# mLSTM value units inside the windowed attention, two score banks, and the merged branches split while the last one is added

## What was changed

The gate unit (`cg`) moves to the units ahead of the attentions. The four value units (`cv`) are computed inside the second attention, 10 steps for one unit: two blocks of one half in each of 8 steps, in two PSUM banks that the scores leave, which now have two banks instead of four; in the ninth step the result is turned, and VectorE copies it in the tenth. The three branches of the gates are unrolled instead of one and a loop over two. `merged` is split into new tiles `m_hi` and `m_lo` (over memory that is free by then, `m_lo` in place) unit by unit while the last branch is added.

```diff
 
 
 
+        m_hi = nc.alloc_sbuf_tensor_at("m_hi", [P, KD, L], F32R, offset=arena_at + 4 * Y)
+        m_lo = nc.alloc_sbuf_tensor_at("m_lo", [P, KD, L], F32R, offset=arena_at + 4 * X)
         hT_hi = sb("hT_hi", [P, KD, L], F32R)
         hT_lo = sb("hT_lo", [P, KD, L], F32R)
         hT = nc.alloc_sbuf_tensor_at("hT", [P, KD, L], F32, offset=int(nc.sbuf_base) - 8 * KD * L)
...
                 l_t, l_ev, l_lo]
 
 
-        UNITS = [(kind, c) for kind, n in (("aq", 4), ("ak", 4), ("av", 4), ("bq", 4), ("bk", 1), ("bv", 1)) for c in range(n)]
+        UNITS = [(kind, c) for kind, n in (("aq", 4), ("ak", 4), ("av", 4), ("bq", 4), ("bk", 1), ("bv", 1), ("cg", 1)) for c in range(n)]
         NAB = len(UNITS)
-        UNITS += [(kind, c) for kind, n in (("cg", 1), ("cq", 4), ("ck", 4), ("cv", 4), ("co", 4)) for c in range(n)]
+        UNITS += [(kind, c) for kind, n in (("cv", 4), ("cq", 4), ("ck", 4), ("co", 4)) for c in range(n)]
+        NV = NAB + 4
         NU = len(UNITS)
         NG = 3 * KD
-        WBLOCK = {"aq": 0, "ak": 1, "av": 2, "bq": 3, "bk": 4, "bv": 4, "cg": 4, "cq": 5, "ck": 6, "cv": 7, "co": 8}
+        WBLOCK = {"aq": 0, "ak": 1, "av": 2, "bq": 3, "bk": 4, "bv": 4, "cg": 4, "cv": 5, "cq": 6, "ck": 7, "co": 8}
         WAT = {"bk": 0, "bv": 1, "cg": 2}
         FIRST = [min(u for u, (k, _) in enumerate(UNITS) if WBLOCK[k] == b) for b in range(9)] + [NU, NU + 4]
 
...
         BTILES = [[1], [1, 2], [1, 2, 3], [2, 3, 4], [3, 4]]
         BHEAD = [0, 4, 1, 5, 2, 6, 3, 7]
         QKB = (0, 3)
+        VSTEP = 10
+
+        def unit_bank(u):
+            return 2 * ((u + 1) % 2)
+
+        def v_bank(x, hf):
+            return 5 + (x + hf) % 2
 
 
         ASTEPS = [(0, None)] + [(i, h) for i in range(1, NT) for h in range(4)]
...
                 if then:
                     then(NT - 1)
 
-            def product(bank, q, before=None):
+            def product(bank, q, before=None, hi=hT_hi, lo=hT_lo):
 
                 for k in range(KD):
                     if before:
                         before(k)
-                    for x, (w, h) in enumerate(((w_hi, hT_hi), (w_hi, hT_lo), (w_lo, hT_hi))):
+                    for x, (w, h) in enumerate(((w_hi, hi), (w_hi, lo), (w_lo, hi))):
                         for b in range(2):
                             mm = pe.matmul(ps[:, bank + b, 0:HALF], w[:, q % 2, k, :], h[:, k, HALF * b:HALF * b + HALF],
                                            start=(k == 0 and x == 0), stop=(k == KD - 1 and x == 2))
...
                 if u >= 2:
                     pe.wait_ge(unit_ev, u - 1)
                 pe.wait_ge(w_split_lo, u + 1)
-                product(2 * (u % 2), u)
+                product(unit_bank(u), u)
 
             def turn_rows(bank, src, rows=P):
 
...
                 def scores(n):
                     i, h = n // 8, BHEAD[n % 8]
                     t0, m = TOK[i]
-                    if n >= 4:
-                        pe.wait_ge(b_m, n - 3)
+                    if n >= 2:
+                        pe.wait_ge(b_m, n - 1)
                     at = 0
                     for k0, w in BKEYS[i]:
-                        mm = pe.matmul(ps[0:m, 3 + n % 4, at:at + w], qB[:, h % 4, t0:t0 + m],
+                        mm = pe.matmul(ps[0:m, 3 + n % 2, at:at + w], qB[:, h % 4, t0:t0 + m],
                                        kB[h // 4][:, 0, k0:k0 + w], start=True, stop=True)
                         at += w
                     mm.then_inc(b_s, 1)
...
                     pe.matmul(o, ptmB[0:META, n % 3, 0:m], vB[0:META, 0, 64 * g:64 * g + 64],
                               start=False, stop=True).then_inc(b_o, 1)
 
+                def v_unit(n):
+
+                    x, step = n // VSTEP, n % VSTEP
+                    u = NAB + x
+                    if step < 8:
+                        hf = step // 4
+                        if step == 0:
+                            pe.wait_ge(w_split_lo, u + 1)
+                            if x >= 1:
+                                pe.wait_ge(rot_ev, POST[u - 1] + 1)
+                        for k in range(2 * (step % 4), 2 * (step % 4) + 2):
+                            for part, (w, h) in enumerate(((w_hi, hT_hi), (w_hi, hT_lo), (w_lo, hT_hi))):
+                                mm = pe.matmul(ps[:, v_bank(x, hf), 0:HALF], w[:, u % 2, k, :], h[:, k, HALF * hf:HALF * hf + HALF],
+                                               start=(k == 0 and part == 0), stop=(k == KD - 1 and part == 2))
+                        if step % 4 == 3:
+                            mm.then_inc(unit_mm if hf else v_mm, 1)
+                    if step == 8:
+                        pe.wait_ge(unit_ev, u + 1)
+                        for j in range(1, NT):
+                            pe.transpose(ps[:, v_bank(x, 0), P * (j - 1):P * j], rawv[:, TOK[j][0]:TOK[j][0] + P], ident)
+                        pe.transpose(ps[0:META, v_bank(x, 1), 0:P], rawv[:, 0:META], ident).then_inc(rot_mm, 1)
+
                 N = 8 * NT
-                for n in range(4):
+                for n in range(2):
                     scores(n)
                 for n in range(N):
-                    if n + 4 < N:
-                        scores(n + 4)
+                    if n + 2 < N:
+                        scores(n + 2)
                     turn(n)
                     if n >= 2:
                         values(n - 2)
+                    v_unit(n)
                 values(N - 2)
                 values(N - 1)
 
...
                         for b in range(2):
                             for k in range(4):
                                 mm = pe.matmul(ps[:, s + 2 + b, 0:HALF], wbw[hf][:, k, P * c:P * c + P],
-                                               arena[:, bass.ds(t * (4 * L) + (Y + k * L + HALF * b), HALF)],
-                                               start=(k == 0), stop=(k == 3))
+                                               outT[:, t, k, HALF * b:HALF * b + HALF], start=(k == 0), stop=(k == 3))
                         if first:
                             mm = branch_tile(u, s)
                         mm.then_inc(gate_mm, 1)
...
                     if m >= 2:
                         pe.wait_ge(y_ev, m - 1)
                     pe.wait_ge(w_split_lo, NU + NG + m + 1)
-                    product(2 * (m % 2), NU + NG + m, (lambda k: pe.wait_ge(m_split_lo, k + 1)) if m == 0 else None)
+                    product(2 * (m % 2), NU + NG + m, (lambda k: pe.wait_ge(m_split_lo, k + 1)) if m == 0 else None,
+                            hi=m_hi, lo=m_lo)
                     if m >= 1:
                         turn(m - 1)
                 turn(KD - 1)
...
                 phase()
                 attention_b()
                 pe.wait_ge(b_tev, 8 * NT)
-                unit(NAB)
+                unit(NV)
                 phase()
                 branch_transposes(oB, 0, lambda i: pe.wait_ge(b_oev, NT))
                 branch_transposes(oA, NT, lambda i: pe.wait_ge(n_norm, i + 1))
                 phase()
-
-                def rows_then_v():
-
-                    pe.wait_ge(g_rows, 1)
 
                 def columns():
                     pe.wait_ge(rot_ev, len(POST))
                     gate_columns()
 
-                units(NAB, NU, {NAB + 2: gate_rows, UNITS.index(("cv", 0)): rows_then_v, UNITS.index(("co", 1)): columns})
+                units(NV, NU, {UNITS.index(("cq", 1)): gate_rows, UNITS.index(("co", 2)): columns})
                 phase()
                 mlstm()
                 phase()
 
                 gates(0, True)
-                with pe.Fori(1, 3) as t:
-                    gates(t, False)
+                gates(1, False)
+                gates(2, False)
                 phase()
                 project_out()
                 norm_transposes(0, False, logits)
...
                     act.activation(ptmB[0:META, n % 3, 0:m], ps[0:META, TB[n % 3], 3 * P:3 * P + m],
                                    ACT.Copy).then_inc(b_tev, 1)
 
+                def v_unit(n):
+
+                    x, step = n // VSTEP, n % VSTEP
+                    u = NAB + x
+                    if step == 5:
+                        act.wait_ge(v_mm, x + 1)
+                        if x >= 1:
+                            act.wait_ge(rot_mm, POST[u - 1] + 1)
+                        act.activation(rawv[:, 0:HALF], ps[:, v_bank(x, 0), 0:HALF], ACT.Copy)
+                    if step == 8:
+                        act.wait_ge(unit_mm, u + 1)
+                        act.activation(rawv[:, HALF:L], ps[:, v_bank(x, 1), 0:HALF], ACT.Copy).then_inc(unit_ev, 1)
+                        split(u + 2)
+
                 exp(0)
                 for n in range(8 * NT):
                     if n + 1 < 8 * NT:
                         exp(n + 1)
                     if n >= 1:
                         evac(n - 1)
+                    v_unit(n)
                     if n % 8 == 7:
 
                         i = n // 8
...
```

(71 more changed lines are left out.)

## The computation

```python
def token_mixer(h, ...):
    z = h @ w_in                                   # 528 x 1024 @ 1024 x 7440
    aq, ak, av, bq, bk, bv, cq, ck, cv, co, cg, gz = jnp.split(z, cuts, axis=-1)
    out_a = diff_attention(rope(aq), rope(ak), av, ...)   # 4 heads, dense
    out_b = windowed_gqa(rope(bq), rope(bk), bv, sink)    # 8 heads, |i-j| <= 128, and meta keys
    out_c = mlstm_mixer(cq, ck, cv, co, cg, ...)          # 4 heads, both directions
    gates = sigmoid(gz.reshape(bsz, length, 3, D_MODEL))
    merged = (gates[:, :, 0] * (out_a @ w_branch[0])
              + gates[:, :, 1] * (out_b @ w_branch[1])
              + gates[:, :, 2] * (out_c @ w_branch[2]))
    return merged @ w_out
```

## The kernel as it stood

| | |
|---|---|
| time, median of 3 runs | 2421.72 us (2410.14 to 2438.26) |
| the profiled execution, its own time | 2405.16 us |
| its span in the profile | 2403.6 us |
| mean granted TensorE clock | 0.923 |
| busy: TensorE (PE), its weight loads (PEld) | 2044.7 us (85%), 1554.4 us (65%) |
| busy: VectorE (DVE), ScalarE (ACT), GpSimd (POOL) | 914.3 us (38%), 560.9 us (23%), 80.1 us (3%) |
| chain that ended last, by engine | PE 70%, DMA 14%, DVE 9%, issue 2% |

### One profiled run, no edit

How to read it: one execution, slowest core, us unless ns; L and a number is a source line. 1 busy time by engine, 2 the same in 40 slices (tenths; PEclk the granted TensorE clock), 3 DMA queues, 4 the chain that set the end, 5 groups by cost and what they waited for, 6 DMA issues and landing times.

```text
span 2403.6 us, 33807 instructions
## 1 busy us (share of the span) xinstructions
PE 2044.7 (85%) x13034; PEld 1554.4 (65%) x13035; DVE 914.3 (38%) x2088; ACT 560.9 (23%) x1096; POOL 80.1 (3%) x151
## 2 busy tenths in 40 slices
PE   5989999999999549778955989999899999549992
PEld 5977799789999413222315977799689999413331
DVE  6556445552224500000035556444642224500016
ACT  2234543411112100000102335543311112101011
POOL 0000000100000100000010000000100000100001
PEclk9999899999999669989976999999989999769995
DMA  6270012122221287988534120012112221185323
GB/s 238 66 289 1 1 36 90 54 71 75 99 72 37 73 288 279 349 335 344 193 113 160 62 71 1 1 36 95 48 70 71 96 73 43 69 292 210 122 79 116
DMA packets 80553, 289.56 MB, mean 120 GB/s; under 512 B 7104, under 2 KB 11456, under 8 KB 72368
## 3 DMA queue, kind: packets, MB, share of 16 engines
q1 hardware_dynamic: 65616, 208.72, 24.3%
q0 software_dynamic: 7456, 55.05, 6.1%
q10 hardware_dynamic: 7360, 24.12, 3.4%
HBM read 248.09 MB, written 39.78 MB: 120 GB/s over the span
## 4 chain that ended last, share of the span: by engine, by line
PE 70%; DMA 14%; DVE 9%; issue 2%; ACT 1%; POOL 1%; SPq 0%; ACTq 0%; POOLq 0%; DVEq 0%
PE ps L642 32%; DMA arena<-in_w_moe 13%; PE ps L890 7%; PE ps L983 5%; PE ps L963 4%; PE ps L970 3%; PE ps L851 3%; PE ps L758 3%; PE ps L700 2%; PE ps L783 2%; PE ps L733 1%; PE ps L784 1%; DVE arena L1366 1%; PE ps L771 1%; DVE arena L1362 1%
## 5 line engine op out<-in xcount | busy, mean ns | idle before, releaser
L642 PE MATMUL ps<-hT_hi,w_hi 128*128 128x264 f32 x2144 | 453.9, 293 | 43.0 <-DVE w_lo L1393 22.7
L642 PE MATMUL ps<-hT_hi,w_lo 128*128 128x264 f32 x2144 | 441.5, 288 | 0.0
L642 PE MATMUL ps<-hT_lo,w_hi 128*128 128x264 f32 x2144 | 441.4, 288 | 0.0
L642 PEld LDWEIGHTS ps<-hT_hi,w_hi 128*128 128x128 f32 x2144 | 340.6, 192 | 51.6 <-issue 22.1
L642 PEld LDWEIGHTS ps<-hT_lo,w_hi 128*128 128x128 f32 x2144 | 338.1, 191 | 0.0
L642 PEld LDWEIGHTS ps<-hT_hi,w_lo 128*128 128x128 f32 x2144 | 337.1, 191 | 0.0
L1393 DVE TENSOR_TENSOR w_lo<-arena,w_hi 128x1024 fp32r<-128x1024 f32 x134 | 163.2, 1219 | 356.9 <-ACT w_hi L1269 262.6
L963 PE MATMUL ps<-arena 128*64 128x512 f32 x704 | 162.5, 616 | 20.9 <-DMA arena<-in_w_moe 15.1
L983 PE MATMUL ps<-arena 128*64 128x512 f32 x704 | 164.8, 623 | 17.9 <-DMA arena<-in_w_moe 11.3
L970 PE MATMUL ps<-arena 128*64 128x512 f32 x704 | 162.0, 614 | 21.2 <-DMA arena<-in_w_moe 21.1
L890 PE MATMUL ps<-arena 128*128 (+1 forms) x768 | 178.7, 386 | 0.0
(11 more groups left out here) (295 smaller groups left out, 2416.3 us busy)
## 6 DMA issues: line engine op xcount, KB each, us to landing
arena<-in_w_moe SPq DMA_DIRECT2D x42, 2048.0 KB, 9.3
arena<-in_w_in SPq DMA_DIRECT2D x28, 2048.0 KB, 8.5
arena<-in_w_moe POOLq DMA_DIRECT2D x18, 2048.0 KB, 10.7
moe_rows<-e SPq DMA_DIRECT2D x2, 6400.0 KB, 32.8
arena<-in_w_branch SPq DMA_DIRECT2D x12, 1024.0 KB, 5.7
arena<-moe_rows ACTq DMA_DIRECT2D x48, 256.0 KB, 8.6
moe_rows<-arena ACTq DMA_DIRECT2D x44, 256.0 KB, 6.7
arena<-in_w_out SPq DMA_DIRECT2D x4, 2048.0 KB, 8.0
```

The costliest lines, as they stand in the source:

```text
L642: mm = pe.matmul(ps[:, bank + b, 0:HALF], w[:, q % 2, k, :], h[:, k, HALF * b:HALF * b + HALF], start=(k == 0 and x == 0), stop=(k == KD - ...
```

## On the chip

Run time went up by 1.2%.

The changed kernel took 2447.3 us (median of 23 runs, 2432.51 to 2462.5), the kernel before 2414.58 us in the same sessions (23 runs, 2401.85 to 2438.26). The ratio is 1.0124, 95% interval 1.0100 to 1.0148: slower, by about 33 us. The two profiled executions are further apart, 2465.5 and 2403.6 us of span, because the clock differs from one execution to the next: the profiled one of the changed kernel, with a mean granted clock of 0.906, took 2467.07 us, longer than each of its 23 timed runs, and that of the kernel before, with 0.923, took 2405.16 us, 9 us less than its median.

A forecast was written before the change was run, and what follows sets the result against it. The prediction took TensorE as the limit where the change acts, with no idle time to fill. Its terms, +26 - 26 + 1 - 1 - 4 = -4 us of 2421.72, gave 2417 us, within 2401 to 2432.

The forecast's parts named there:

- Score banks two deep: no stall: Second attention: the score of step n+2 waits for the row maximum of step n, some 4.6 us; no stall expected.
- VectorE gets about 2 us more in one step of ten: Second attention: VectorE's added work, about 2 us in one step of ten, was expected to cause no stall.
- The clock: 4 us won: Start of the first layer's second attention: denser value matmuls shorten 11 us at half clock, about 4 us gained.
- Value units, +26 and -26 us: Four value units take about 26 us out of the unit stage and bring 26 us into the second attention.
- The scans' wait stays: Unit stage: TensorE's 3.42 us wait behind VectorE's scans stays, as they still stand at the fourth query unit.
- The merged split: +0.5 us, paid back by unrolling: Before the output projection: early splitting of merged branches costs +0.5 us per layer; unrolled loops give back as much.
- The strongest way to slower: row maxima late in each of 32 steps, 2460 us: Second attentions, both layers: TensorE waits about 0.6 us per full step, 38 us, ending at 2460; slower by over 1%: 0.04.

## Review

### Why the prediction was wrong

It was said that nothing would change, 2417 us within 2401 to 2432. The change made the kernel slower, 2447.3 us against 2414.58, ratio 1.0124 (1.0100 to 1.0148). The main cause is the score banks two deep: put into the kernel before by themselves they made it 2506.83 us against 2415.09, ratio 1.0357 (1.0298 to 1.0415). In the changed kernel the loss shows as 16 us of waits of TensorE, 11 us of which went when VectorE's order alone was changed, and as more time at half clock, 14.7 us of length times (1 - granted clock) on the mean of all executions (213.2 against 198.5 us).

**"Score banks two deep: no stall" failed, and this is the step that decided.** The prediction followed one dependency, that the scores of step n + 2 wait for the maximum of step n, and found it satisfied, as it was: no wait for a maximum grew in the full tiles. It did not follow what else VectorE does behind those maxima. Once per row tile VectorE scales the finished tile out of its bank, in program order behind the maximum of step n + 2. With four banks that maximum's scores had come two steps earlier, and VectorE stood ready for the tile. With two banks they come in the same step, so the scaling is late and TensorE's next values wait for it: 7.2 us per layer in four waits, with 0.8 us behind ScalarE 16 us over both layers. With the scaling put ahead of the maximum, the changed kernel took 2435.02 us (1.0087, 1.0048 to 1.0127, which still overlaps the change's own interval) and its waits for the scaling fell to 1.7 us per layer. Those 1.7 us belong to another remark of the prediction, "VectorE gets about 2 us more in one step of ten": the copy of the value rows and the low part of a weight chunk stood ahead of the scaling there, and with two banks alone the waits were 5.4 us per layer, not 7.2.

**"The clock: 4 us won" failed in sign.** The value matmuls were thought to make the start of the stage denser and to shorten the half clock, of which the prediction saw 11 us; it lasted 14 us, from 241 to 255. That stretch went from 14 us in one layer and none in the other to 27 us in both, and more stretches followed the waits. Length times (1 - granted clock) over both second attentions went from 8.8 to 44.2 us in the profiled executions. That is more than usual, as the profiled execution of the changed kernel was slower than each of its timed runs; by all executions the clock cost 14.7 us. With value matmuls kept out of the tiny first tile the first stretch fell to 14 and 17 us. How much this says is limited by the scatter: with the early scaling and the value matmuls left in, one layer had 27 us and the other none. Keeping the value matmuls out of that tile changed no time by itself (2444.16 us, 1.0124, 1.0084 to 1.0163); together with the early scaling it gave 2425.23 us, 1.0040 (1.0006 to 1.0074). So two edits of order, which leave banks and work alone, take back two thirds of the loss.

**What a wait costs here was not thought of at all.** With four banks and nothing changed but waits of 0.6 to 2.1 us put in by hand, four per layer and 9.3 us in sum, the kernel before took 2504.36 us, ratio 1.0377 (1.0325 to 1.0430). Its granted clock in the two second attentions was 0.58 and 0.66, 0.92 and 0.98 without them. The sum had no idle time and would have priced it by its own length; in this kernel nearly all of its price is the half clock behind it. In the changed kernel the two parts are of one size, 16 us of waits and 14.7 us of clock, and taking most of the waits away by the early scaling won about their own length (12 us) and left the clock's part as it was (213.3 us). The Trainium skill, on the page "TensorE: Matmul & The Clock Gate", section "What's actually happening", says that "the default state is throttled, and activity releases the throttle"; by that rule, that the clock falls behind idle time, the trace with the added waits agrees: 1.00 up to the wait of 2.09 us at 1572 us, 0.51 from 1575 to 1609 us. The rule's other half, that activity releases the throttle, is not plain in these runs: with two banks, the early scaling and no value units the clock stayed at 0.50 for the 40 us from 242 to 282 us, in which TensorE's rows show no idle time, and there the measurement decides. The same page, section "A second HAM failure mode: psum-queue depth-cycling", tells of a kernel whose cycling through PSUM banks made TensorE idle briefly between groups, so that its clock swung. The trace agrees: the clock was 1.00 ahead of the 2.98 us wait at 272 us and 0.62 on the mean from 275 to 283 us.

**Value units in the attention helped the clock, though not where it was expected.** Two banks alone cost 92 us; the whole change, with two banks and the value units, cost 33 us. The traces point to a reason: behind the waits, read in stretches of 1 us, half clock lasted 38 us on the mean with the attention's own matmuls alone (seven times, 3 to 58 us, in the kernels with two banks alone and with the added waits), and 8 us where value matmuls stood among them (four times, 3 to 14 us, in the changed kernel). Also, each of those seven waits that came at full clock was followed by a fall, in the changed kernel four of eight. Further waits came within some of the long stretches and may have drawn them out. With the scaling early and two banks but no value units, the first stretch lasted 48 us in both layers although TensorE was busy throughout; with value units in the full tiles it lasted 17 us. That the value matmuls are the reason rests on these pairs of kernels; the clock was not varied by itself.

**"Value units, +26 and -26 us" held.** At full clock and without the 8.0 us of waits the attention takes 107 us, 81.1 to 82.7 us before: 25 us per layer. The unit stage lost 31.9 us, of which one unit of 6.3 us is the shift by the gate unit, which the first unit stage took on.

**"The scans' wait stays" held**, 3.43 us after 3.42. **"The merged split: +0.5 us, paid back by unrolling" held in kind.** From the end of the last addition to the first matmul of the output projection it was 1.67 us and is 1.95 us, +0.3. Across the border of two branches the start of a gate unit follows the one before by 9.68 us, with the loop still there by 10.15 us:

```profile
647.29 5.86 PE ps L642 x48
...
657.44 6.12 PE ps L642 x48
```

**"The strongest way to slower: row maxima late in each of 32 steps, 2460 us" had the right part and the wrong mechanism.** Four waits per layer did it, for another result of VectorE, and the clock made them dear.

The prediction also took its clock from one execution. The profiled one of before had no half clock in the mLSTM stage of the first layer (62.6 us) and 0.86 in the second (69.6 us); the changed kernel had 0.84 in both, but so had the kernel before with nothing but a changed second attention (0.86 in both layers, three kernels). Those 8 us of the first layer between the profiles are not known to be an effect of the change.

Open: what starts the long half clock of two banks at the very start of the stage. With two banks, the early scaling and no value units the kernel took 2449.07 us against 2412.64 (1.0154, 1.0103 to 1.0205), with 0.76 of the clock in both attentions and a single new wait of 0.5 us in the tiny tile. In the changed kernel with both edits of order it can be no more than the 10 us that remain (ratio 1.0006 to 1.0074, or 1 to 18 us).

### What to carry to other kernels

When buffers ahead of an engine get fewer, follow every instruction that stands in program order behind the one that now comes later, not only the consumer of the buffer: a release such as the copy out of an accumulator should stand ahead of work that waits for fresh data. In a stage that TensorE bounds with small fp32 matmuls, price a wait of 1 to 2 us by what the clock does behind it, and look at the granted clock of that stage in a second execution before an idle microsecond is counted as one. An order edit is cheap to try, and here it was worth more than the move of work.

### What the runs showed of the hardware

Waits of TensorE of 0.6 to 2.1 us, four times in about 80 us of dense fp32 matmuls, took the granted clock of the stage to 0.58 and 0.66, from 0.92 and 0.98. Without matmuls of a value unit among them, all seven waits of 1.2 to 2.1 us that came at full clock were followed by half clock, for 3 to 58 us; with them, four of eight, for 3 to 14 us. The engine may show no idle row and still stay at 0.50: in the 40 us from 242 to 282 us of the kernel with two banks and the early scaling, for one (its busy time is modelled, so gaps too short for a row are not excluded). Stretches of the same length began at the same place in both layers there (48 us in each), while other kernels had 14 us in one layer and none in the other, so a single profile tells little of what the half clock will cost.
